# Column tiles for the SSM kernel and norm products, half an output map on VectorE, V transposes in one bank, masks first in the scores

## The diff under test

The kernel products of `prep` go to two column tiles, partitions 0 to 47 and 64 to 111, in turn, and ScalarE copies them out in four pieces instead of two. The norm products go to four column tiles of 32 partitions, one for each of the two k and the two q tiles; all have 264 columns now, ScalarE also squares the first 12 columns of q, and the sums are written to DRAM by four DMAs instead of two. Component 0 of the second output map is built by VectorE at step 7 instead of by GpSimd. The V transposes go to bank 7, in three parts behind units 10, 12 and 14. In the scores, the mask products of a bank come before its products of q and k.

```diff
          5: [("square", 0)], 6: [("square", 1)],
-         7: [("square", 2)], 8: [("square", 3), ("prep", 0)], 9: [("state", 0), ("norms", 0)],
-         10: [("prep", 1), ("out_map", 2)], 11: [("readout", 0), ("state", 1)],
-         12: [("prep", 2), ("turn_v", 0), ("out_map", 3)] + [("scale", i) for i in range(4)], 13: [("readout", 1), ("state", 2)],
-         14: [("prep", 3), ("turn_v", 1)], 15: [("readout", 2), ("state", 3)],
+         7: [("square", 2), ("out_map", 1)], 8: [("square", 3), ("prep", 0)], 9: [("state", 0), ("norms", 0)],
+         10: [("prep", 1), ("turn_v", 0), ("out_map", 2)], 11: [("readout", 0), ("state", 1)],
+         12: [("prep", 2), ("turn_v", 1), ("out_map", 3)] + [("scale", i) for i in range(4)], 13: [("readout", 1), ("state", 2)],
+         14: [("prep", 3), ("turn_v", 2)], 15: [("readout", 2), ("state", 3)],
          16: [("readout", 3)],
...
-NORM_ROWS = (0, 32)
-TURN_BANK = (4, 4)
+NORM_TILE = 32
+TURN_BANK = 7
 HOUTS = 3
...
-        def turned_v(t):
-
-            return [(k0, k1, ps[:, TURN_BANK[t] + bank, 0:(k1 - k0) * P]
-                     .rearrange("p (k h d) -> p k h d", h=2, d=DH))
-                    for bank, k0, k1 in ((0, 0, 4), (1, 4, 5))]
+        def turned_v(i):
+
+            if i == 0:
+                return (v2[:, 4, :, 0:DH], v2[:, 4, :, DH:2 * DH],
+                        ps[:, TURN_BANK, 0:2 * P].rearrange("p (h d) -> p h d", d=DH))
+            h = slice(2 * (i - 1), 2 * i)
+            return (v2[:, 0:4, h, 0:DH], v2[:, 0:4, h, DH:2 * DH],
+                    ps[:, TURN_BANK, :].rearrange("p (k h d) -> p k h d", h=2, d=DH))
...
                 sp.wait_ge(rows_set, 1)
-                for n, row in enumerate(NORM_ROWS):
-                    sp.dma_start(norm_dram[4 * n:4 * n + 4].rearrange("r b c -> r (b c)"),
-                                 row_r[row:row + 4, :]).then_inc(norm_out, 16)
+                for i in range(4):
+                    row = NORM_TILE * i
+                    sp.dma_start(norm_dram[2 * i:2 * i + 2].rearrange("r b c -> r (b c)"),
+                                 row_r[row:row + 2, :]).then_inc(norm_out, 16)
...
-                sp.wait_ge(norm_out, 32)
+                sp.wait_ge(norm_out, 64)
                 for i in range(4):
-                    is_k, t, _ = norm_of(i)
-                    w = HL if is_k else HLL
+                    w = HL if norm_of(i)[0] else HLL
                     for h in range(2):
                         sp.dma_start(halves(sq[i][h * DH:h * DH + DH, 0:2 * w], w),
-                                     norm_dram[(0 if is_k else 4) + 2 * t + h, :, 0:w]
+                                     norm_dram[2 * i + h, :, 0:w]
                                      .partition_broadcast(DH)).then_inc(norm_in[i], 16)
...
                 for i in range(4):
-                    is_k, t, _ = norm_of(i)
-                    row = NORM_ROWS[0 if is_k else 1] + 2 * t + h
-                    link(pool.memset(sel[h * DH:h * DH + DH, i, row:row + 1],
-                                     1.0 / DH if is_k else 1.0))
+                    link(pool.memset(sel[h * DH:h * DH + DH, i, h:h + 1],
+                                     1.0 / DH if norm_of(i)[0] else 1.0))
             pool.memset(pw[:, 1, 0, :], 0.0).then_inc(masks_set, 1)
...
                              .broadcast_to([P, PAIRS, NC - 1])).then_inc(decay_set, 1)
-            output_map(1, (0, 1))
+            output_map(1, (1,))
             input_map(1)
...
                 act.wait_ge(drained, unit + 1)
+                if not is_k:
+                    act.activation(sq[i][:, LL:L], qT[:, t, 0:LATE0], ACT.Square)
                 act.activation(sq[i][:, 0:w], (kT if is_k else qT)[:, t, 0:w], ACT.Square)\
...
-                rows = slice(0, NORM_ROWS[1] + 4)
                 act.wait_ge(ss_ps, 1)
-                act.activation(halves(row_v[rows], HL), psum2(6, HL, rows), ACT.Identity,
-                               bias=eps[rows]).then_inc(ss_v, 1)
+                act.activation(halves(row_v, HL), psum2(6, HL), ACT.Identity,
+                               bias=eps[:]).then_inc(ss_v, 1)
                 act.wait_ge(ss_v, 1)
-                link(act.activation(row_r[rows], row_v[rows], ACT.Ln))
-                act.activation(row_r[rows], row_r[rows], ACT.Exp, scale=-0.5).then_inc(rs_a, 1)
+                link(act.activation(row_r, row_v, ACT.Ln))
+                act.activation(row_r, row_r, ACT.Exp, scale=-0.5).then_inc(rs_a, 1)
...
                 for g in range(2):
-                    ins = act.activation(kern[:].rearrange("h (r g) c -> h g r c", g=2)[:, g],
-                                         ps[2 * GH * g:2 * GH * g + GH, 6, :]
-                                         .rearrange("h (r c) -> h r c", c=P), ACT.Copy)
+                    for i in range(2):
+                        p0 = ST * i + 2 * GH * g
+                        ins = act.activation(kern[:].rearrange("h (r i g) c -> h g i r c", i=2, g=2)
+                                             [:, g, i],
+                                             ps[p0:p0 + GH, 6, 0:RP // 2 * P]
+                                             .rearrange("h (r c) -> h r c", c=P), ACT.Copy)
                 ins.then_inc(kern_raw, 1)
-            def turn_v(t):
-
-                act.wait_ge(v_t, t + 1)
-                for k0, k1, src in turned_v(t):
-                    ins = act.activation(v2[:, k0:k1, 2 * t:2 * t + 2, 0:DH], src, ACT.Copy)
-                ins.then_inc(vh_set, 1)
+            def turn_v(i):
+
+                act.wait_ge(v_t, i + 1)
+                high, _, src = turned_v(i)
+                act.activation(high, src, ACT.Copy).then_inc(vh_set, 1)
...
                     dve.wait_ge(y_ps, r - HOUTS + 1)
+                if r == 1:
+                    dve.wait_ge(pw_set, 1)
                 map_part(dve, link, r, 0, mod_flat)
...
-            def turn_v(t):
-
-                dve.wait_ge(vh_set, t + 1)
-                h = slice(2 * t, 2 * t + 2)
-                for k0, k1, src in turned_v(t):
-                    ins = dve.tensor_tensor(v2[:, k0:k1, h, DH:2 * DH], src,
-                                            v2[:, k0:k1, h, 0:DH].bitcast(F32), ALU.subtract)
-                ins.then_inc(vl_set, 1)
+            def turn_v(i):
+
+                dve.wait_ge(vh_set, i + 1)
+                high, low, src = turned_v(i)
+                dve.tensor_tensor(low, src, high.bitcast(F32), ALU.subtract).then_inc(vl_set, 1)
...
                 pe.wait_ge(sq_ready, 4)
-                rows = slice(0, NORM_ROWS[1] + 4)
                 for c in range(2):
                     for i in range(4):
-                        w = HL if norm_of(i)[0] else HLL
-                        ins = pe.matmul(ps[rows, 6 + c, 0:w], sel[:, i], sq[i][:, c * w:(c + 1) * w],
-                                        start=i == 0, stop=i == 3, skip_group_check=True)
+                        c0 = c * (HL if norm_of(i)[0] else HLL)
+                        ins = pe.matmul(ps[NORM_TILE * i:NORM_TILE * (i + 1), 6 + c, 0:HL],
+                                        sel[:, i], sq[i][:, c0:c0 + HL],
+                                        start=True, stop=True)
                 ins.then_inc(ss_ps, 1)
...
                 pe.wait_ge(h_pool, r + 1)
-                if r >= 2:
-                    pe.wait_ge(h_dve, r - 1)
-                for i in range(RP):
+                if r:
+                    pe.wait_ge(h_dve, r)
+                for k in range(RP // 2):
                     for c in range(2):
-                        ins = pe.matmul(ps[0:3 * GH, 6, i * P:(i + 1) * P],
-                                        bpair[:, c, r * RP + i, :],
-                                        hout[r % HOUTS][:, c, i, 0:T8, :].rearrange("p i h -> p (i h)"),
-                                        start=c == 0, stop=c == 1)
+                        for half in range(2):
+                            i = 2 * k + half
+                            p0 = ST * half
+                            ins = pe.matmul(ps[p0:p0 + 3 * GH, 6, k * P:(k + 1) * P],
+                                            bpair[:, c, r * RP + i, :],
+                                            hout[r % HOUTS][:, c, i, 0:T8, :]
+                                            .rearrange("p i h -> p (i h)"),
+                                            start=c == 0, stop=c == 1)
                 ins.then_inc(k_ps, 1)
...
-            def turn_v(t):
-
-                pe.wait_ge(drained, U_V + t + 1)
-                for kb in range(5):
-                    ins = pe.transpose(ps[:, TURN_BANK[t] + kb // 4, (kb % 4) * P:(kb % 4 + 1) * P],
+            def turn_v(i):
+
+                mine = ((0, 4), (1, 4)) if i == 0 else [(i - 1, kb) for kb in range(4)]
+                pe.wait_ge(drained, U_V + (1 if i == 1 else 2))
+                for n, (t, kb) in enumerate(mine):
+                    ins = pe.transpose(ps[:, TURN_BANK, n * P:(n + 1) * P],
```

(46 more changed lines are left out.)

## The program it belongs to

```python
xn = rmsnorm(h, norm1_g)
proj = xn @ w_in
q, k, v, u, gates = jnp.split(proj, [...], axis=-1)
q = rmsnorm(q.reshape(b, l, SB_HEADS, SB_HEAD_DIM), q_norm_g)
k = rmsnorm(k.reshape(b, l, SB_HEADS, SB_HEAD_DIM), k_norm_g)
attn = stick_breaking_attention(q, k, v)
y = s5_ssm(uf, ssm_a_re, ssm_a_im, ssm_log_step, ssm_b_re, ssm_b_im, ssm_c_re, ssm_c_im, ssm_d)
g = jax.nn.gelu(y)
ssm = g * jax.nn.sigmoid(g @ w_glu + b_glu)
mixed = sigmoid(gate_a) * (attn @ w_attn_proj) + sigmoid(gate_s) * (ssm @ w_ssm_proj)
h = h + mixed @ w_o
xn = rmsnorm(h, norm2_g)
up = causal_dwconv(xn @ w_up, conv_w, conv_b)
h = h + (silu(gate_f) * val_f) @ w_down
```

## Where the time went without the edit

| | before |
|---|---|
| device time, median of 3 runs | 715.85 us (714.85 to 717.0) |
| the profiled execution | 715.46 us, its span 713.8 us |
| TensorE (PE) busy | 706.5 us (99%) |
| VectorE (DVE) busy | 414.2 us (58%) |
| ScalarE (ACT) busy | 319.8 us (45%) |
| GpSimd (POOL) busy | 188.3 us (26%) |
| granted TensorE clock | full in all 40 slices |

### Its profile

The page is one execution under the profiler, slowest core; times in us unless marked ns, Lnnn a source line. Parts: engine busy times, 40 slices in busy tenths (PEclk is TensorE's granted clock), DMA queues, the critical chain, the costliest instruction groups (busy, mean ns, idle before and its releaser), DMA issues.

```text
span 713.8 us, 13993 instructions
## 1 busy us (share of the span) xinstructions
PE 706.5 (99%) x5552; PEld 673.0 (94%) x5552; DVE 414.2 (58%) x557; ACT 319.8 (45%) x474; POOL 188.3 (26%) x215
## 2 busy tenths in 40 slices
PE   9999999999999999999999999999999999999998
PEld 7899899999999999999999999999999998888887
DVE  5763388868787756545765666666666662222221
ACT  4764343558788654435443434443333432211120
POOL 8899999930000022232011010101011110000000
PEclk9999999999999999999999999999999999999999
DMA  9173544445211233333333333232333343333331
GB/s 231 57 202 78 107 117 96 96 100 165 60 38 58 63 90 111 89 91 91 90 97 99 95 88 88 88 88 88 88 92 94 102 119 101 96 96 96 96 96 45
DMA packets 140521, 69.25 MB, mean 97 GB/s; under 512 B 24068, under 2 KB 138472, under 8 KB 140480
## 3 DMA queue, kind: packets, MB, share of 16 engines
q1 hardware_dynamic: 140319, 68.65, 35.1%
q10 hardware_dynamic: 160, 0.02, 0.0%
HBM read 63.19 MB, written 4.28 MB: 95 GB/s over the span
## 4 chain that ended last, share of the span: by engine, by line
PE 89%; ACT 4%; SPq 2%; DVE 2%; issue 1%; DMA 1%; POOL 0%; ACTq 0%; DVEq 0%; POOLq 0%
PE ps L1796 80%; PE ps L1822 1%; SPq L524 1%; PE ps L2037 1%; PE ps L1846 1%; PE ps L1979 1%; PE ps L2004 1%; ACT xh L973 1%; ACT hi L904 1%; SPq L617 1%; PE ps L1944 1%; PE ps L1855 1%; PE ps L1913 1%; PE ps L1896 0%; PE ps L2021 0%
## 5 line engine op out<-in xcount | busy, mean ns | idle before, releaser
L1288 DVE TENSOR_TENSOR lo<-raw,hi 128x1024 fp32r<-128x1024 f32 (+2 forms) x102 | 135.6, 1330 | 155.2 <-ACT hi L904 154.8
L1796 PE MATMUL ps<-xh,hi 128*128 128x256 f32 (+2 forms) x1088 | 220.7, 284 | 0.1
L1796 PE MATMUL ps<-xh,lo 128*128 128x256 f32 (+2 forms) x1088 | 219.4, 283 | 0.0
L1796 PE MATMUL ps<-xl,hi 128*128 128x256 f32 (+2 forms) x1088 | 219.3, 283 | 0.0
L904 ACT ACTIVATE hi<-raw 128x1024 fp32r<-128x1024 f32 (+2 forms) x102 | 111.5, 1093 | 240.7 <-PE ps L1796 229.0
L1796 PEld LDWEIGHTS ps<-xh,hi 128*128 128x128 f32 x1088 | 168.5, 189 | 1.7 <-issue 0.8
L1796 PEld LDWEIGHTS ps<-xh,lo 128*128 128x128 f32 x1088 | 169.2, 190 | 0.0
L1796 PEld LDWEIGHTS ps<-xl,hi 128*128 128x128 f32 x1088 | 168.7, 189 | 0.0
L887 POOL TENSOR_TENSOR cv<-cv 128x512 f32<-128x512 f32 x22 | 28.4, 1290 | 228.4 <-DVE cv L1748 228.4
L1796 PE MATMUL ps<-ah,hi 128*128 128x512 f32 (+1 forms) x198 | 74.1, 374 | 0.0
L1796 PE MATMUL ps<-al,hi 128*128 128x512 f32 (+1 forms) x198 | 73.1, 369 | 0.0
(11 more groups left out here) (291 smaller groups left out, 970.0 us busy)
## 6 DMA issues: line engine op xcount, KB each, us to landing
raw<-in_w_up_dram SPq DMA_DIRECT2D x88, 256.0 KB, 3.1
raw<-in_w_in_dram SPq DMA_DIRECT2D x52, 256.0 KB, 3.4
raw<-in_w_down_dram SPq DMA_DIRECT2D x16, 384.0 KB, 3.5
raw<-in_w_down_dram SPq DMA_DIRECT2D x16, 320.0 KB, 4.0
raw<-in_w_o_dram SPq DMA_DIRECT2D x16, 256.0 KB, 3.0
xtok<-in_x_dram SPq DMA_DIRECT2D x4, 512.0 KB, 5.3
raw<-in_w_ssm_proj_dram SPq DMA_DIRECT2D x8, 256.0 KB, 2.9
out_dram<-yt SPq DMA_DIRECT2D x7, 256.0 KB, 2.4
```

The lines of the kernel that those rows point to most:

```text
L1288: dve.tensor_tensor(lo[slot][:, 0:n * P], raw[slot][:, 0:n * P], hi[slot][:, 0:n * P].bitcast(F32), ALU.subtract)\
L1796: ins = pe.matmul(o, weights[w], acts(a, c), start=start and i == 0, stop=stop and i == 2)
```

## Timing with the edit

Slower: a run takes 0.7% more time than it did.

The kernel after the change took 721.32 us (median of 7 runs, 719.05 to 722.91) where the kernel before took 715.85 us: a ratio of 1.007, 95% interval 1.006 to 1.0081. It is slower by 0.7%. The profiled execution is the longest of the seven, 722.91 us with a span of 721.2 us, so differences read from the trace (7.4 us in all) are somewhat larger than that of the medians (5.5 us).

The account below looks back on a forecast made before the run. TensorE, busy 706.5 of 713.8 us, was taken to set the end; 3.2 us (kernel products), 2.3 (norm products) and 0.5 (scores) made 6.0, less 0.2 for small waits; forecast 710.0 us, range 708.0 to 713.8.

Parts of the forecast that it names:

- the kernel products: In `prep`: written to two column halves in turn, a round falls from 1.88 to 1.08 us; four rounds give 3.2 us.
- the norm products: On TensorE: 3.46 us on four column tiles falls to an assumed 1.2 us, a gain of 2.3 us.
- the scores: Attention scores: three changes from masks to scores in each of four heads are 0.7 us, of which 0.5 is counted.
- the half map: Half an output map moved from GpSimd to VectorE: three added instructions of about 1.15 us, with VectorE only 30% busy.
- sixteen kernel products: The kernel products of one round, taken as 1.88 us, 117 ns each, one behind the other.
- Most of the gain lies ahead of the chain through the DMA queue, which starts at a readout's end and so moves along.: Between first output map and scores: the DMA chain would start earlier with TensorE, keeping most of the gain; no separate size.
- small waits: A deduction of 0.2 us from the gain.
- bank 7 takes that wait away, so TensorE may run ahead there.: At the V transposes, which started right as ScalarE's window copy ended: bank 7 removes that wait; no size given.
- The other side: Products wait for ScalarE and VectorE, lengthened by copies and map (3.4 us); map alone makes 719.2 us; slower had chance 0.04.

## Afterwards

### Why the prediction was wrong

The forecast was 710.0 us; measured were 721.32 us against 715.85 us before. In each of the four SSM rounds TensorE makes a preparation, later the products that VectorE's state round starts from, and then a readout that needs the result of that state round; between these steps it works on weights. The main cause: half an output map was moved from GpSimd to VectorE, so GpSimd came 4.7 us earlier to a block of eight scalings of the residual (12.5 us), and this block, lying over VectorE's third state round, stretched it from 7.0 to 13.4 us. TensorE, which needs that round for its third readout, waited 5.6 us, and its granted clock then fell to 0.50, which cost 3.8 us more: with products put into the wait the clock stayed full, and from the third readout to the fourth took 10.2 us instead of 13.9. Two runs show the cause: with only the half map given back to GpSimd the kernel took 717.06 us (ratio to the kernel before 1.0019, 0.9999 to 1.0039), and with only the block held until that round was done 715.74 us (1.0006, 0.9986 to 1.0026).

- **The saving on TensorE was sized right.** The prediction took 3.2 us for the kernel products, 2.3 us for the norm products and 0.5 us for the scores, 6.0 us in all. Measured were 3.5, 2.6 and 0.5 us, 6.6 us in all. Its "sixteen kernel products" are sixteen rows of eight products; the ratio that it used does not depend on that.
- **The step that failed first: "Most of the gain lies ahead of the chain through the DMA queue, which starts at a readout's end and so moves along."** It does not move along. In the kernel before, the queue waited for a readout's end by a hair (106.55 us, next issue at 106.62). But the issues ahead of it read the norms back, and these start when VectorE has finished the norm rows, at 99 us in both kernels: VectorE takes them up behind its first state round (95.5 us before, 95.9 after), though ScalarE was through with them 3.0 us earlier after the change. With TensorE faster this is what binds: of 5.2 us saved ahead of the fourth preparation, some 4.5 us are spent in three new waits, and it starts at 132.91 us after and at 132.96 us before. With the V transposes put back and the block held until 240 us, so that both new causes of waits before the readouts were gone, the third head's products with V still started at 215.81 us (before: 215.99), and with the queue reading the norms back behind the second Toeplitz matrix as well at 214.40 us.
- **The step that failed by more: the half map was priced on the engine that takes it** ("three instructions of about 1.15 us", while VectorE was "only 30% busy"), and 0.2 us were taken off for small waits. On that engine it took 4.7 us instead of 3.4, and TensorE did not wait for it. What the engine that gives it away would start earlier, and on top of what, was not asked: TensorE's idle time rose from 7.3 to 17.2 us. The row of the block stood in the trace before: it began at 136.8 us, over the last two instructions of the third state round, which took 1.90 us where those of the fourth took 0.77.
- **"bank 7 takes that wait away, so TensorE may run ahead there."** The V transposes had waited for ScalarE's window copy, by 0.1 us at most before; with the shorter products and the old banks, the block spread out, it was 1.9 us, so that wait did go. But the readouts use bank 7 too. They now waited for VectorE's low part of V, which comes behind a weight and the kernels in its order: 2.2 and 1.0 us ahead of the first two readouts, and 2.0 of the 5.6 us ahead of the third. With the V transposes alone put back the kernel took 718.12 us (1.004, 1.0026 to 1.0054): the third readout still waited 2.0 us, but the clock stayed full behind it. So the shared bank made the collision dearer, and the shares of block and bank do not add up. Where the block was spread out instead, bank 7 gained 1.9 us up to the fourth head's products with V.
- **The other side was named, for the wrong reason and with too small a chance (0.04).** It had TensorE run ahead and wait for a longer VectorE, at 719.2 us; but VectorE got longer by the collision, not by the map's 3.4 us. The half map alone, on the kernel before, took 716.07 us (ratio 0.9997 to 1.0043): in its profile TensorE came so late to the third readout that a state round stretched to 142.0 us cost nothing.

The Trainium skill, "SBUF — State Buffer", section "Who interferes with whom", states that VectorE instructions with two inputs in SBUF contend with GpSimd instructions that read SBUF, and that this contention is an exclusive lock. The trace agrees: beside the block, products of 264 columns took 1.5 us and scans 1.7 us that took 0.4 to 0.7 us apart from it, while a product of 528 columns with one input in PSUM took its usual 0.7 us.

What stays open: how much would be left of the 6.6 us with the block where it meets no one. The three places that were tried (behind the third state round, at 240 us, in the projection stage) each met VectorE again. Two numbers give an idea: with the block in the projection stage the fourth head's products with V started at 231.71 us, 2.3 us earlier than before the change, and with the block behind the third state round the four of ten executions that kept the full clock took 714.0 to 714.7 us, where the kernel before took 715.6 us beside them.

### What to carry to other kernels

When work is taken off an engine, ask what that engine starts earlier and with whom it then collides; here a block of GpSimd instructions that read SBUF was as good as time taken from VectorE's instructions with two inputs in SBUF. Before a saving on the busiest engine is booked, look for the next path beside it that ends at the same place in both cases: here an engine that was 99% busy saved 5.2 us and gained 0.05 us at 133 us. When a buffer is shared to take a wait away, list the waits that its other users then inherit, in the order in which the engine serves them.

### What the runs showed of the hardware

- Beside GpSimd's scalings (1.3 us alone, 1.6 us here) the length of a VectorE instruction with both inputs in SBUF mattered little: 264 columns took 1.5 to 1.8 us and 528 columns 1.7 us, about one scaling each.
- The granted clock fell after waits of quite different lengths: after 5.6 us without products in the kernel after the change, after 2.1 us with the block held, after 2.2 us at the second preparation with the half map given back, and after 3.1 us at the fourth preparation with the V transposes alone put back. It stayed full after 3.1 us at that same place with both new waits taken away, and after 2.2 us before the first readout after the change. The length of the wait alone did not decide it.
- Eight f32 products of 128 columns stand as sixteen rows in the trace; 40 such products took 9.0 us, 225 ns each, at full clock.
